# Attention scores from a split q and k: q's high and low part stacked on 128 partitions, two rounded 32-bit products for each block

### What does this kernel compute?

```python
def neighbourhood_attention(q, k, v, rpb):
    ...
    qg = q.reshape(b, rows, GRID_W, h, dh) * (dh ** -0.5)
    kg = k.reshape(b, rows, GRID_W, h, dh)
    ...
        s = jnp.einsum('bqhd,bjkhd->bhqjk', qr, kb).astype(jnp.float32)
        ...
        s = jnp.where(col_in[:, None, :], s + bias[None], -jnp.inf)
        p = jax.nn.softmax(s.reshape(b, h, GRID_W, kh * GRID_W), axis=-1)
        ...
        return jnp.einsum('bhqjk,bjkhd->bqhd', p, vb)
```

### What does the change do?

q is split on ScalarE into a high part, rounded to the `F32R` form, and on VectorE into the low part that is left. For each head both are put on top of each other: the high part on the head's own 64 partitions, the low part on the other 64, so that `Qs[:, h, :]` fills 128 partitions. k's high part is laid on both halves (`Kh`, four copies on ScalarE, of which two in `repeat_k`); its low part lies on the half of q's high part, with zeros on the other (`Kl`). One product of `Qs` with `Kh` then gives high times high plus low times high, a second one with `Kl` adds high times low. TensorE waits for both before it makes the scores. The new tiles lie where the gain and the last tile of the residual were landed, so these two loads move from the second step to the end, behind the last scores.

```diff
--- before.py
+++ after.py
@@ -516,6 +516,9 @@
 
             def __init__(self, phase):
                 self.mix = tensor_at("M_last", 0, [P, 3, T], F32R)
+                self.q_split = tensor_at("Q_split", 12096, [P, 2, T], F32R)
+                self.k_high = tensor_at("K_high", 13632, [P, 2, T], F32R)
+                self.k_low = tensor_at("K_low", 10224, [P, T], F32R)
                 self.r = Region(phase, NR - 2 * KC * 512)
 
             def __call__(self, at, *dims):
@@ -2006,6 +2009,8 @@
             qF, kF, y = (place(o, T) for o in (768, 1536, 3072))
             z = [place(0, T), place(2304, T)]
             values = place.v
+            Qs, Kh, Kl = place.q_split, place.k_high, [place.k_low[:, :], place.mix_low[:, :]]
+            ROWS_OF = [slice(0, 64), slice(64, P)]
 
             last_hi, last_lo = [place.mix[:, 1, :], place.mix[:, 2, :]], [place.mix[:, 0, :], place.mix_low[:, :]]
 
@@ -2039,6 +2044,7 @@
                     "bm_ready", "scored", "max_ready", "prob_ready", "prob_normed", "p_turned", "pT_ready",
                     "pv_done", "gated", "hi_ready"))
             gain_landed, prompt_gated = sem("n_gain_landed"), sem("n_prompt_gated")
+            qk_high, k_twice, qk_low = (sem("n_" + x) for x in ("qk_high", "k_twice", "qk_low"))
             bias_landed = [sem("n_bias_landed0"), sem("n_bias_landed1")]
             res_landed, squared, rooted, inverted, normed, done, stored, gain_up, done_last = (
                 sem("n_" + x) for x in ("res_landed", "squared", "rooted", "inverted", "normed", "done", "stored",
@@ -2099,16 +2105,15 @@
                         values.shift(sp, 0)
                     if block_after(n):
                         values.load(sp, n // 4)
-                    if n == 1:
-                        sp.wait_ge(begun.mixed, 12)
-                        sp.wait_ge(begun.x1_stored, 16)
-                        sp.dma_start(gain, post_g[1:2, :].broadcast_to([P, D])).then_inc(gain_landed, 16)
-                        load_res(sp, 2)
                     if n == LAST:
                         load_pairs(12)
 
                 def end():
                     load_out(sp, 1, slice(14 * P, 16 * P))
+                    sp.wait_ge(begun.x1_stored, 16)
+                    sp.wait_ge(scored, 2 * PAIRS)
+                    sp.dma_start(gain, post_g[1:2, :].broadcast_to([P, D])).then_inc(gain_landed, 16)
+                    load_res(sp, 2)
                     sp.wait_ge(pv_done, PAIRS)
                     for part in range(2):
                         load_res(sp, part)
@@ -2204,6 +2209,23 @@
                             i = act.activation(PT[r0:r1, h, j, :], bk[2][r0:r1, c0:c0 + P], ACT.Copy)
                         i.then_inc(pT_ready, 1)
 
+                def split_q(n):
+                    act.wait_ge(dense_free, HF["act"].value + 2)
+                    for h, f in enumerate(ROWS_OF):
+                        i = act.activation(Qs[f, h, :], qF[f, :], ACT.Copy)
+                    i.then_inc(qk_high, 1)
+
+                def split_k(n):
+                    act.wait_ge(dense_free, HF["act"].value + 2)
+                    for h, f in enumerate(ROWS_OF):
+                        i = act.activation(Kh[f, h, :], kF[f, :], ACT.Copy)
+                    i.then_inc(qk_high, 1)
+
+                def repeat_k(n):
+                    for h, f in enumerate(ROWS_OF):
+                        i = act.activation(Kh[ROWS_OF[1 - h], h, :], kF[f, :], ACT.Copy)
+                    i.then_inc(k_twice, 1)
+
                 def high(n, a):
                     act.wait_ge(gated, n + 1)
                     act.activation(last_hi[a] if n >= LAST - 1 else Mh[:, a, :], y, ACT.Copy).then_inc(hi_ready, 1)
@@ -2218,17 +2240,22 @@
                     take_spans(act, qF, scale=1.0 / 8)
                     if prev:
                         probs(n - 1, 1)
+                    split_q(n)
                     if n == LAST:
                         act_take(act, [lambda b: act.activation(kF[:, 0:NP_], b[:, 0:NP_], ACT.Copy),
                                        lambda b: act.activation(kF[:, NP_:T], b[:, 0:NS], ACT.Copy)],
                                  between=lambda: take_pt(n - 1, (0,)))
+                        split_k(n)
+                        repeat_k(n)
                         take_pt(n - 1, (1,))
                     else:
                         take_spans(act, kF)
+                        split_k(n)
                         if out_after(n):
                             out_units()
                         if prev:
                             take_pt(n - 1)
+                        repeat_k(n)
                     if n == LAST:
 
                         def between():
@@ -2331,7 +2358,20 @@
 
                 Z0 = HF["dve"].value
 
+                def low_parts(n):
+                    if n == 0:
+                        for h in range(2):
+                            c.add(dve.memset(Kl[h][ROWS_OF[1 - h], :].bitcast(F32), 0.0))
+                    dve.wait_ge(qk_high, 2 * n + 1)
+                    for h, f in enumerate(ROWS_OF):
+                        dve.tensor_tensor(Qs[ROWS_OF[1 - h], h, :], qF[f, :], Qs[f, h, :].bitcast(F32), ALU.subtract)
+                    dve.wait_ge(qk_high, 2 * n + 2)
+                    for h, f in enumerate(ROWS_OF):
+                        i = dve.tensor_tensor(Kl[h][f, :], kF[f, :], Kh[f, h, :].bitcast(F32), ALU.subtract)
+                    i.then_inc(qk_low, 1)
+
                 def step(n, a, prev):
+                    low_parts(n)
                     if prev:
                         gate(n - 1)
                         if n < LAST:
@@ -2398,6 +2438,8 @@
                     if block_after(n):
                         pe.wait_ge(values.taken, NT * (n // 4) + 4)
                     pe.wait_ge(out_added, OF["pe"].value + 2)
+                    pe.wait_ge(k_twice, n + 1)
+                    pe.wait_ge(qk_low, n + 1)
                     for b in IN_ORDER:
                         bk, c0, w, q0, k0, _, _ = B[b]
                         if n and b == 2:
@@ -2407,9 +2449,10 @@
                         if b == 0 and block_after(n):
                             pe.wait_ge(values.taken, NT * (n // 4) + NT)
                         for h in range(2):
-                            f = slice(64 * h, 64 * h + 64)
-                            mm = pe.matmul(A[3 * h + bk][:, c0:c0 + w], qF[f, q0:q0 + P], kF[f, k0:k0 + w],
-                                           start=True, stop=True)
+                            pe.matmul(A[3 * h + bk][:, c0:c0 + w], Qs[:, h, q0:q0 + P], Kh[:, h, k0:k0 + w],
+                                      start=True, stop=False)
+                            mm = pe.matmul(A[3 * h + bk][:, c0:c0 + w], Qs[:, h, q0:q0 + P], Kl[h][:, k0:k0 + w],
+                                           start=False, stop=True)
                             if b == IN_ORDER[-1]:
                                 mm.then_inc(scored, 1)
```

### What does the profiler show before the change?

The page is one execution under the profiler, slowest core; times in us unless marked ns, Lnnn a source line. Parts: engine busy times, 40 slices in busy tenths (PEclk is TensorE's granted clock), DMA queues, the critical chain, the costliest instruction groups (busy, mean ns, idle before and its releaser), DMA issues.

```text
span 2143.2 us, 31195 instructions
## 1 busy us (share of the span) xinstructions
PE 2099.4 (98%) x12580; PEld 1789.7 (84%) x12580; DVE 1089.1 (51%) x1866; ACT 800.1 (37%) x1943; POOL 924.6 (43%) x623
## 2 busy tenths in 40 slices
PE   8999999999999999999999999999999999999997
PEld 7888887788898888787788887888888888888885
DVE  4104332598898898897712233144333423541447
ACT  4123122465464555473322111143424323432343
POOL 5533332333343343325742332654454445544544
PEclk9999999999999999999999999999999999999999
DMA  5221112335232233235331111322131223123213
GB/s 189 90 68 53 51 50 74 137 98 143 80 109 80 70 118 100 78 119 173 125 125 50 50 50 50 96 87 68 59 88 59 68 59 96 40 68 86 69 50 118
DMA packets 206685, 184.19 MB, mean 86 GB/s; under 512 B 23916, under 2 KB 172684, under 8 KB 206541
## 3 DMA queue, kind: packets, MB, share of 16 engines
q1 hardware_dynamic: 206541, 182.20, 27.7%
HBM read 168.19 MB, written 12.21 MB: 84 GB/s over the span
## 4 chain that ended last, share of the span: by engine, by line
PE 50%; DVE 4%; issue 1%; ACT 0%; DMA 0%; POOL 0%; DVEq 0%; POOLq 0%; ACTq 0%
PE bank L214 25%; PE bank L264 9%; PE bank L574 6%; PE bank L2411 2%; PE bank L2439 2%; PE bank L1067 2%; PE bank L2422 2%; PE bank L1093 1%; DVE acc L944 1%; PE bank L1131 1%; DVE acc L940 1%; DMA R<-macc_dram 0%; PE bank L447 0%; DVE R L422 0%; PE bank L2483 0%
## 5 line engine op out<-in xcount | busy, mean ns | idle before, releaser
L188 POOL TENSOR_SCALAR Wh<-Wraw 128x1024 fp32r<-128x1024 f32 x217 | 245.9, 1133 | 1100.2 <-issue 755.2
L214 PE MATMUL bank<-Hh,Wh 128*128 128x512 f32 (+1 forms) x1936 | 664.6, 343 | 3.2 <-ACT R L817 1.4
L214 PE MATMUL bank<-Hl,Wh 128*128 128x512 f32 (+1 forms) x1936 | 652.0, 337 | 0.0
L214 PE MATMUL bank<-Hh,Wl 128*128 128x512 f32 (+1 forms) x1936 | 651.0, 336 | 0.0
L191 POOL TENSOR_TENSOR Wl<-Wraw,Wh 128x1024 fp32r<-128x1024 f32 x217 | 550.6, 2537 | 18.1
L214 PEld LDWEIGHTS bank<-Hh,Wh 128*128 128x128 f32 x1936 | 367.7, 190 | 51.0 <-issue 10.8
L214 PEld LDWEIGHTS bank<-Hh,Wl 128*128 128x128 f32 x1936 | 367.3, 190 | 39.0
L214 PEld LDWEIGHTS bank<-Hl,Wh 128*128 128x128 f32 x1936 | 367.9, 190 | 36.6 <-issue 1.7
L298 DVE TENSOR_TENSOR acc<-bank,acc 128x512 f32<-128x512 f32 x240 | 165.0, 690 | 166.3 <-PE bank L264 165.5
L264 PE MATMUL bank<-Wh,Mh 128*128 128x512 f32 x528 | 208.7, 395 | 8.7 <-DVE acc L298 7.6
L264 PE MATMUL bank<-Wh,Ml 128*128 128x512 f32 x528 | 205.7, 390 | 0.0
(11 more groups left out here) (259 smaller groups left out, 3124.0 us busy)
## 6 DMA issues: line engine op xcount, KB each, us to landing
Wraw<-in_na_w_in_dram SPq DMA_DIRECT2D x80, 512.0 KB, 3.8
Wraw<-in_ssd_w_in_dram SPq DMA_DIRECT2D x57, 512.0 KB, 4.2
Wraw<-in_w_out_dram SPq DMA_DIRECT2D x48, 512.0 KB, 3.3
R<-acs_dram SPq DMA_DIRECT2D x16, 1536.0 KB, 6.8
Wraw<-in_w_mem_kv_dram SPq DMA_DIRECT2D x32, 512.0 KB, 3.9
R<-gs_dram SPq DMA_DIRECT2D x32, 128.0 KB, 3.5
R<-R SPq DMA_DIRECT2D x32, 128.0 KB, 3.6
macc_dram<-acc SPq DMA_DIRECT2D x1, 3072.0 KB, 11.5
```

Source lines behind the costliest of these rows:

```text
L188: pool.tensor_scalar(Wh[:, s, :], Wraw[:, s, :], 1.0, 1.0, ALU.mult, ALU.mult).then_inc(pool_c, 1)
L214: mm = pe.matmul(DB[h.k % 2][:, 0:t1 - t0], w[:, k, :], x[:, k, t0:t1], start=(k == 0 and i == 0), stop=(k == KC - 1 and i == 2))
```

### What were the times without the change?

| | us |
|---|---|
| time before, median of 3 runs | 2145.27 (2142.4 to 2147.19) |
| the profiled execution, span | 2143.2 |
| TensorE busy with products | 2099.4 (98%) |
| VectorE busy | 1089.1 (51%) |
| ScalarE busy | 800.1 (37%) |
| GpSimd busy | 924.6 (43%) |

### What was predicted before the run?

The prediction took TensorE to set the end in the attention layer. Score products and about +2.2 us in the last pair summed to about +3 us, giving 2148 us, range 2143 to 2175 us.

### Faster or slower?

About level: a run takes 0.23% more time than it did.

The kernel became slower by a little: 2150.26 us (2148.08 to 2154.07, 12 runs) against 2145.68 us (2142.40 to 2148.66, 12 runs), a ratio of 1.0023 with a 95% interval of 1.0015 to 1.0031.

What follows compares the result with a forecast made beforehand.

Steps and rivals of the forecast that it cites:

- the rounded products gain TensorE nothing: Attention layer's score blocks: same 24 instructions and widths per pair, 2.3 to 2.7 us against 2.26 us, so no gain.
- -1 to +3 us: Forecast change in TensorE's time over the whole attention layer from making the scores with rounded products.
- the six copies and four subtractions: Per pair, added on ScalarE and VectorE: in most steps beside the gate's dense product, costing nothing; not in the last pair.
- the last pair pays: Last head pair: four ScalarE copies, 3.3 us, delay the second head's turned probabilities; about +2.2 us on the path.
- this term: Last pair's delay: products with v wait for ScalarE until near 2080.7 instead of starting at 2078.51, about +2.2 us.
- the sum: All forecast changes to the kernel's time together: about +3 us.
- The strongest other way: Score blocks: rounded products four times slower below 256 columns, time near 2195 us; half that penalty, about 2160 us.

### Why was the prediction right in direction and short in size?

The main cause of the outcome: in the last of the 16 head pairs ScalarE makes four copies of k (3.4 us) ahead of the turned probabilities that TensorE needs for the products with v. TensorE idles for 2.16 us, and behind the idle time its clock falls to the lower level, so that these products take 4.51 us instead of 2.77 us. Together this is 3.9 us of the 4.9 us that the traces show; the medians differ by 4.6 us. With the copies moved behind the probabilities, and nothing else changed, the kernel took 2146.83 us instead of 2150.26 us, the idle time was gone and the products with v took 2.84 us.

Point by point:

- That the rounded products gain TensorE nothing was right. The prediction counted the same 24 instructions with the same columns for a pair's scores and gave them 2.3 to 2.7 us, where they took 2.26 us before; they took 2.73 us. In the pairs whose widest scores had to wait for the gate before, the longer block takes the place of that wait and costs nothing. In the four pairs that did not wait it costs 0.27 us each, about 1 us in all. The prediction had -1 to +3 us; the -1 does not follow from its own block times, which are all above 2.26 us.
- That the six copies and four subtractions cost nothing beside the dense products was right: with all of them kept and the scores made by the plain products, the stretch from the first pair to the last pair but one took 641.98 us, against 641.95 us before.
- That the last pair pays was right, and so was its delay of the products with v: 2.2 us forecast, 2.16 us idle. The step that failed is that this term ended there. It left the products behind the idle stretch at their old 2.77 us, and they took 4.51 us, 1.74 us that the sum had at nothing. With nine otherwise useless products put into the idle stretch they took 2.84 us at a granted clock of 1.00, and the last pair lost 1.66 us less.
- The strongest other way, a rounded product four times slower below 256 columns, does not exist here: products of 160 columns started every 0.11 us, and every 0.07 us with half the weight columns.
- The predicted 2148 us lies 2.3 us under the measured 2150.26 us. The low clock, 1.7 us, is most of it; 0.4 us more come from the time before, 2145.68 us in these runs and not the 2145.27 us that the sum started from. The prediction held a change within 0.2% for the likeliest outcome (0.54, and 0.38 for slower); with the low clock the kernel came out slower by 0.23%.

The Trainium skill, "TensorE: Matmul & The Clock Gate", section "What's actually happening", says that the array's clock has two states, 1.2 and 2.4 GHz, and that lack of activity puts it into the lower one. The traces agree: 1.00 in the 2.9 us before the idle stretch, a mean of 0.62 over the 4.5 us behind it, 1.00 where the stretch was filled.

The same page of the Trainium skill, section "LDWEIGHTS (loading the stationary operand)", puts the time of a weight load at its number of columns divided by 1.2, in ns; by estimate that is 107 ns for 128 columns and 53 ns for 64. The pace agrees: 0.11 us between the starts of narrow products with 128 weight columns, and with 64 the starts follow the streamed columns (0.07 us for 160). The rows of the loads themselves read longer in the traces, 0.19 us and 0.13 us, and so are no measure of the pace.

### What carries over to other kernels?

A product's pace is the larger of two: what its streamed columns take, and what its weight columns set. Here 128 weight columns set 0.11 us, nearly as much as 256 streamed columns take (0.12 us). Before trading a plain form for a split one, measure the pace of the plain one: here the plain scores took 2.26 us for the same number of instructions and columns, and the split ones 2.73 us.

Work added to an idle engine is free only where nothing behind it in that engine's order is awaited. Look at the first and the last step, where the usual cover is missing or the order is another.

An idle stretch on the engine that sets the end costs its length and, where the clock falls, the slower work behind it; here 2.16 us of idle time cost 3.9 us.

### What did the runs show of the hardware that was not expected?

- After 2.16 us without a product the granted clock fell, with the kernel as changed and with the plain products alike (products with v 4.51 us in both, against 2.77 us). Nine products put into that stretch, their results unused, kept the clock at 1.00 and saved 1.66 us.
- Behind a shorter idle time, 1.9 us ahead of the output projection, the clock fell in three of the six profiled executions and not in the other three: the same 24 products took up to 7.36 us or about 5.85 us. What decides between the two is open.
- Rounded products with 128 weight columns started 0.11 us apart at 160 streamed columns as at 192; with 64 weight columns they started 0.07 us and 0.09 us apart.
